# Laying the next mixer over every tick of a half-step, and the searches as one even series across the boundary

**Trace summary.** The page is one execution under the profiler, slowest core; times in us unless marked ns, Lnnn a source line. Parts: engine busy times, 40 slices in busy tenths (PEclk is TensorE's granted clock), DMA queues, the critical chain, the costliest instruction groups (busy, mean ns, idle before and its releaser), DMA issues.

```text
span 4355.5 us, 42055 instructions
## 1 busy us (share of the span) xinstructions
PE 3616.1 (83%) x13468; PEld 2026.8 (47%) x13468; DVE 2553.8 (59%) x6604; ACT 1005.8 (23%) x2140; POOL 2536.8 (58%) x2420
## 2 busy tenths in 40 slices
PE   7786788998887798799987689889988668787878
PEld 6565454554542374455542256456545225222334
DVE  2536875753567756663458755467345778545442
ACT  2321122330221222332121223223122122111111
POOL 0202446765567645664667734577555777777773
PEclk9678898999999998898999999889999999999999
DMA  4025777787899887787999968667789999999996
GB/s 171 21 79 205 270 262 251 264 295 274 307 363 375 327 317 269 253 273 263 336 380 369 362 229 294 227 240 279 281 289 350 356 358 348 397 377 381 348 382 239
DMA packets 331050, 1270.02 MB, mean 292 GB/s; under 512 B 38336, under 2 KB 39616, under 8 KB 313808
## 3 DMA queue, kind: packets, MB, share of 16 engines
q0 software_dynamic: 299520, 1090.65, 69.2%
q1 hardware_dynamic: 31312, 176.67, 10.9%
HBM read 1259.74 MB, written 7.44 MB: 291 GB/s over the span
## 4 chain that ended last, share of the span: by engine, by line
PE 50%; POOL 16%; DMA 12%; DVE 12%; issue 7%; DVEq 3%; ACT 1%; ACTq 0%; SPq 0%; POOLq 0%
PE Y L774 20%; PE A L473 11%; DMA GV<-in_vtab,IDX 10%; POOL GU L990 8%; POOL GV L990 7%; PE D L687 4%; PE A L748 3%; DVE GU L1700 2%; PE A L505 2%; PE SCP L525 2%; PE A L664 2%; DMA GU<-in_utab,IDX 1%; POOL R L927 1%; DVE R L1398 1%; DVE R L1415 1%
## 5 line engine op out<-in xcount | busy, mean ns | idle before, releaser
L774 PE MATMUL Y<-GV,DIAG 128*128 128x512 f32 x4096 | 2054.7, 635 | 436.3 <-DMA GV<-in_vtab,IDX 405.6
L990 POOL DMA_INDIRECT GU<-in_utab,IDX x1024 | 1173.9, 1146 | 836.9 <-DVE GU L1700 473.6
L1700 DVE SCALAR_TENSOR_TENSOR GU<-GU,X 128x1024 f32<-128x1024 f32 x1024 | 1237.1, 1226 | 618.5 <-DMA GU<-in_utab,IDX 615.7
L990 POOL DMA_INDIRECT GV<-in_vtab,IDX x1024 | 1128.2, 1102 | 609.2 <-PE Y L774 384.5
L774 PEld LDWEIGHTS Y<-GV,DIAG 128*128 128x128 f32 x4096 | 764.3, 199 | 1495.2 <-issue 1256.1
L473 PE MATMUL A<-XT,WR 128*128 128x264 f32 (+1 forms) x2496 | 581.1, 389 | 16.3 <-ACT R L1191 10.4
L473 PEld LDWEIGHTS A<-XT,WR 128*128 128x128 f32 x2496 | 482.2, 194 | 143.8 <-issue 64.0
L1232 ACT ACTIVATE DIAG<-C,WGT 128x128 f32<-128x128 f32 x1024 | 367.1, 391 | 608.5 <-PE Y L774 440.1
L927 POOL TENSOR_TENSOR R<-R 128x256 f32<-128x256 f32 (+3 forms) x256 | 114.0, 478 | 211.0 <-PE SCP L525 121.9
L525 PE MATMUL SCP<-R,C 128*32 128x64 f32 (+3 forms) x512 | 110.8, 374 | 117.9 <-DVE R L1415 117.7
L687 PE MATMUL D<-WR,R 96*128 96x256 f32 (+3 forms) x800 | 180.9, 386 | 0.2 <-POOL R L945 0.2
(11 more groups left out here) (216 smaller groups left out, 3042.8 us busy)
## 6 DMA issues: line engine op xcount, KB each, us to landing
WR<-in_wstream SPq DMA_DIRECT2D x96, 1024.0 KB, 7.1
WR<-in_wstream SPq DMA_DIRECT2D x36, 1280.0 KB, 8.6
GU<-in_utab,IDX POOLq DMA_INDIRECT x1024, 6.3
GV<-in_vtab,IDX POOLq DMA_INDIRECT x1024, 6.3
R<-in_lnp SPq DMA_DIRECT2D x14, 512.0 KB, 7.9
SS<-in_st_in SPq DMA_DIRECT2D x12, 384.0 KB, 4.6
out_st_s<-SS SPq DMA_DIRECT2D x12, 384.0 KB, 5.1
WR<-in_wstream SPq DMA_DIRECT2D x16, 256.0 KB, 5.9
```

Source lines behind the costliest of these rows:

```text
L774: last = nc.tensor.matmul(Y[0:rows, c], scaled, GV[:, v % RV, c], start=(j == 0), stop=(j == end - 1))
L990: pool.indirect_dma_start(ring[:, i % places, :], None, table, bass.IndirectOffsetOnAxis(ap=idx, axis=0)).then_inc(fetched[i % places], 16)
L1700: nc.vector.scalar_tensor_tensor(out=u, in0=u, scalar=1.0, in1=X[:, tile_of(g), :], op0=ALU.mult, op1=ALU.mult, accum_out=SCORE[:, g % 2, ...
```

**Timings so far.**

- median of 3 runs: 4360.23 us (4348.1 to 4364.99)
- the profiled execution, its own time: 4357.25 us
- its span, first to last instruction: 4355.5 us
- PE busy: 3616.1 us, 83%
- DVE, POOL, ACT busy: 2553.8, 2536.8, 1005.8 us
- mean granted TensorE clock: 0.93

**Computes.**

```
mix = W_out [GLA heads | retention heads | HGRN2 heads](x W_in)     # the mixer
x   = LayerNorm(ALPHA*x + mix)
x   = LayerNorm(ALPHA*x + PEER(x))                                  # the experts
x   = x + (p[i] W_ple) * sigmoid(x W_ple_gate)                      # the embedding
```

**Patch.** Two numbers are new, and the searches' ticks are made by another rule.

- The mixer stages of half-steps 0 to 2 are spread up to tick 256 of the half-step, not 196. The first tick of the spread stays (30, or 25 with an embedding). The last scores come at tick 254, not 194.
- The 64 parts of blocks 2s+2 and 2s+3 become one even series. It begins two ticks behind the first scores (tick 233, 232 or 235 of half-step s) and ends at tick 66 of half-step s+1. That is 64 parts in 91, 100 or 89 ticks (0.70, 0.64 or 0.72 of a part in a tick), where it was 0.5. Of the first block, 15, 11 or 16 parts now fall into the next half-step; the second block begins there at tick 22, 18 or 23, not 0.
- The sample searches and what follows them move four ticks back (66 to 70).
- Stages of half-step 3 and everything before tick 30 stay. No instruction is added or removed.

```diff
+SPREAD, SEARCHED = 256, 68
...
-    _spread(_own, STEP_AT[_s] + _lead, STEP_AT[_s] + (196 if MIXED[_s] is not None else 70))
+    _spread(_own, STEP_AT[_s] + _lead, STEP_AT[_s] + (SPREAD if MIXED[_s] is not None else 70))
...
-    _searches(2 * _s + 1, [_a + i * (1 if _s == 0 else 2) for i in range(PH * 4)])
+    if _s == 0:
+        _searches(1, [_a + i for i in range(PH * 4)])
     if _s + 1 < STEPS4:
-        _last = STEP_AT[_s + 1] - 4
-        _ticks, _t = [], 0
+        _begin, _end = TICK["s", _s + 1, 0] + 2, STEP_AT[_s + 1] + SEARCHED
+        _ticks = [_begin + i * (_end - _begin) // (PH * 8) for i in range(PH * 8)]
         for _i in range(PH * 4):
-            _from = TICK["s", _s + 1, _i // 8] + 2
-            _t = max(_t + 1, _from)
-            _ticks.append(max(_t, _last - (PH * 4 - _i) * 2))
-        for _i in range(PH * 4 - 2, -1, -1):
-            _ticks[_i] = min(_ticks[_i], _ticks[_i + 1] - 1)
-        _searches(2 * _s + 2, _ticks)
+            assert TICK["s", _s + 1, _i // 8] < _ticks[_i] < STEP_AT[_s + 1] + _i // 4 * TOPK - RU
+        _searches(2 * _s + 2, _ticks[:PH * 4])
+        _searches(2 * _s + 3, _ticks[PH * 4:])
...
-    _a = STEP_AT[2 * _L + 1] + 66
+    _a = STEP_AT[2 * _L + 1] + SEARCHED + 2
```

**Outcome.** The edit saved 3.1% of the run time.

The changed kernel takes 4222.48 us (median of 4 runs, 4212.29 to 4225.11), the kernel before 4362.61 us (median of 4). The ratio is 0.9687, 95% interval 0.9667 to 0.9706: 3.1% faster, where I had said 4.6%. The range of 4075 to 4290 us holds it.

The account below looks back on a forecast made before the run. PE, 0.90 busy, was taken to bound the mixed ticks and supply (DMAs, POOL's gathers) the plain ones. Terms -504 + 320 - 43 = -227, plus 28 of friction, gave -199 from 4357.25: 4160 us said, range 4075 to 4290.

Parts of the forecast that it names:

- Step 1, 2 and 3: Half-steps 0 to 2: 180 plain ticks leave, -504 us; `Y` at 1.97 us a tick, +320; stage work unchanged, 1089 us.
- Step 4: PE's idle time in mixed ticks falls from 233 to 190 us, as added ticks cover chain waits: -43 us.
- Step 5: DMAs in the mixed ticks must supply 321 GB/s, allowed but without much room: +15 us, bounds 0 and 184.
- Rival B: Mixed ticks: supply takes over, no more than 300 GB/s as gathers and weights' stream collide; 4330 us, chance 0.09.
- Step 6: DVE around the boundary: added search parts fill DVE to 0.97 in half-step 3's first ticks, delaying dots and `fetch_u`; +8 there.
- Step 7: First search part, two ticks behind its scores: DVE waits for ACT's copy, but hidden; 0 us, 24 without cover.
- rival A: Mixed ticks: gain only from covered ticks, idle time stays 233 us and `Y` 2.04 a tick; 4252 us, chance 0.20.
- C: Rival: handoffs in each tick, not PE's work, make mixed ticks long; added ticks cost 4.66 us; 4695 us, chance 0.07.

Follow-up runs that it names:

- experiment 7: Changed kernel with v gathered in 2 KB rows, one half serving both halves of the product (another result): 4223.98 us, ratio 0.9704 to the kernel before.
- experiment 8: Kernel before the change with v gathered in 2 KB rows, one half used for both (another result): 4355.32 us, ratio 1.0008.
- experiment 5: Changed kernel with PE alone running keys `sc`, `x1t`, `x2t` and what follows them one tick later: 4215.81 us, ratio 0.9674 to the kernel before.
- experiment 4: Changed kernel with the output projection cut by token tile, same total weight: 4149.46 us, ratio 0.9527 to the kernel before.
- experiment 6: Kernel before the change with the output projection cut by token tile: 4325.88 us, ratio 0.9935.
- experiment 1: Kernel before with only the searches moved to the changed kernel's ticks, mixer stages still up to tick 196: 4359.32 us, ratio 0.9992.
- experiment 3: Changed kernel with half-step 3's block 7 searched every 2.2nd tick up to 92, sample searches behind: 4216.89 us, ratio 0.9661 to the kernel before.
- experiment 10: Changed kernel with both the projection cut by tile and half-step 3's searches thinned: 4137.08 us, ratio 0.9494 to the kernel before.

**Why the prediction was right or wrong, point by point.**

**What bounds the kernel.** Right in its main line: PE in the mixed ticks, something else in the plain ones, and an added tick costs PE's `Y` instead of a plain tick. For the plain ticks I left it open between the DMAs and POOL; experiments 7 and 8 point to POOL, with the holds of its gathers as part of the price.

**Step 1, 2 and 3** (plain ticks, `Y`, stage work). -507, 1.96 us and -22 against -504, 1.97 us and 0. That stage work got 22 us shorter I had not expected.

**Step 4** (PE's idle time) failed, in sign: 283 us where I said 190, from 233. I had taken the idle time as waits for chains "begun a few ticks before", which more ticks would cover, and scaled the fourth feature group's idle time to all stages. Two things were wrong in that. The chain is begun and met in one tick by all engines, and its waits did not change with the stages' distance: 129 and 134 us. (In experiment 5 a tick of offset halves the larger of them.) And one stage of the mixer, the output projection, puts 8.8 or 13.2 us of PE's work into single ticks. The 29 ticks that it was given cost 2.92 us each, a plain tick's time. Had they cost 1.7, the change would have been faster by some 35 us more; the cut measures 34 to 42 us for the same, by stages or by times (experiments 4 and 6). The projection explains 28 of the 50 us by which idle time grew. Another 22 are in the chain stages, where the waits for gathers grew, and even with the cut the idle time is 230 us and not 190. I had PE's digits fall inside a half-step before me and did not go by stages through the ticks.

**Step 5** (DMAs, +15) rested on a wrong reading, that "321 lies below every rate at which PE waits for supply". In the kernel before, PE already waits 15.0 and 10.3 us for gathers in two projection windows at 275 and 267 GB/s. The limit that it priced is hardly there: experiment 4 moves 359 to 373 GB/s in this stage with 5.8 us of idle time, and halving v's bytes gives it 10 us (experiment 7). The waits for gathers did grow, by 52 us, half of it in the projection, where POOL's queue stands behind DVE's. Rival B named the symptom and gave it the wrong cause.

**Step 6** (DVE around the boundary): +18 measured, 13 said. The mechanism was mis-stated in part. A search part costs 1.0 to 1.4 us in a plain tick, before the boundary as after it (experiment 1), so it is not only the overflow of a full engine. That the full engine adds to it fits experiments 3 and 10, where ten parts cost 0.9 us each in the full ticks and 0.4 to 0.5 behind them.

**Step 7** (the new wait at part 0). It is there three times, and hidden as said: DVE's waits in the changed kernel from 1221 us on hold

```profile
DVE VV L1614 <- ACT R L1195: 17.7, 3, 7.1
```

and in the queries' windows PE has no idle time at all (122.0 of 122.0 us, 117.3 of 117.3, 115.2 of 115.2).

**The rivals.** The measured time lies between the forecast and rival A (4252), which kept the idle time as it was and the clock with it: A had the idle time nearer, the forecast the clock. C has an added tick cost as much as a plain one or more; that holds in one stage, at 2.92 us.

**By its own signs.** The prediction named idle time that grows with the ticks and waits for `GV` gathers in the mixed ticks as signs of being wrong, and both came (233 to 283 us, 40 to 92). The stretches took 2694.8 us where it said 2640, half-step 3's first 70 ticks 227.9 where it said 220, and PE's wait for L1415 in half-step 1 is 39.5 us, not shorter than 35.9. `Y` at 1.96 and the three hidden waits came as said, and the clock nearly (0.94 to 0.96 for "0.95 or more").

**Luck.** Step 4 was off by 93 us and the whole by 62. The 22 us of shorter stage work and the 15 us of step 5, which lie in the measured idle time, took back 37. Without them the result would still lie in the range, near its upper end.

Two readings in it are off and change nothing: the first decays take 4.42 us a tick, not 4.5, and of PE's 35.9 us for L1415 only 19.5 lie in them.

**What to carry to other kernels.**

When work is laid out over the turns of a loop, price an added turn stage by stage, and ask whether the stage's work is in that turn or in one turn of ten. Where a unit of work is longer than the rings' cover (here 13.2 us against five ticks of `Y` in 8.9), cut it before spreading it: here the spread alone is worth 140 us, with the cut 213. A wait between engines that meet in the same turn does not get shorter with distance, and a share of 0.99 of the DMA engines is no proof that bytes bind: halve the bytes and look, and look too whether something else got longer.

**What the runs showed of the hardware that was not expected.**

- The DMA engines' share stood at 0.97 to 1.01 at 361 to 393 GB/s. With half of v's bytes it is 0.85 at 281 GB/s in experiment 8's plain ticks, and those ticks are not shorter. A share near 1 of packets' time was no measure of what the kernel would gain from fewer bytes.
- A gather instruction on POOL is held by a dot that is already running. In the trace of the kernel before, the 779 gathers that begin while DVE is idle take 0.93 to 0.98 us. The 578 that begin inside a dot with more than 0.15 us of it left take that rest and 0.81 us (median). In the timeline above, the gather at 1050.20 stands through three dots that follow one another, to 1053.36, and ends 0.82 us after the last: 3.98 us. The dot has two inputs in SBUF. The 22 gathers that begin inside a DVE instruction with one input in PSUM (L1429, L1573, L1606, L1707) take 0.93 to 0.95 us. The Trainium skill ("SBUF — State Buffer", "Who interferes with whom") says that a DVE instruction with two SBUF inputs and a GpSimd one that reads SBUF block each other. The trace agrees: the gather reads its indices in SBUF, and with the second input in PSUM the hold is gone. No run changed the dots' inputs, so this rests on comparing instructions of one trace.
